# Feed-forward weight loads of 2 MB, with 16 KB rows in pairs of neighbouring slots

**Profiler page.** One profiled execution on the slowest core, in us unless ns is written; L12 is line 12 of the kernel. 1 busy time (PEld: TensorE's weight loads), 2 busy tenths in 40 slices (PEclk: granted clock), 3 DMA queues, 4 the chain that ended last, 5 costly groups with the idle time before them and its releaser, 6 DMA issues.

```text
span 616.0 us, 6273 instructions; the slowest of 8 cores (605.5 to 616.0 us)
## 1 busy us (share of the span) xinstructions
PE 543.6 (88%) x2474; PEld 289.4 (47%) x2474; DVE 181.6 (29%) x286; ACT 187.3 (30%) x311; POOL 47.7 (8%) x67
## 2 busy tenths in 40 slices
PE   4999999999999999999989999999877676775665
PEld 3887566666766657654644444443222121231211
DVE  3595525649554484644422000000000000000000
ACT  5572647665643574423321111010100010000000
POOL 1122001001211020123002000000000000000000
PEclk9888998999999999999989988889999999999999
DMA  7999999997788799989999999999999999999995
GB/s 234 330 327 349 342 331 307 350 325 282 260 267 309 266 338 327 349 301 328 324 348 340 331 348 347 328 340 337 340 347 341 345 332 326 353 349 346 328 349 180
DMA packets 29525, 198.71 MB, mean 323 GB/s; under 512 B 3336, under 2 KB 4232, under 8 KB 6328
## 3 DMA queue, kind: packets, MB, share of 16 engines
q1 hardware_dynamic: 28080, 195.31, 93.3%
q0 software_dynamic: 752, 2.27, 1.6%
q10 hardware_dynamic: 664, 0.73, 0.3%
HBM read 197.38 MB, written 0.92 MB: 322 GB/s over the span
## 4 chain that ended last, share of the span: by engine, by line
PE 62%; DMA 31%; ACT 2%; DVE 2%; issue 1%; POOL 1%; SPq 0%; ACTq 0%; DVEq 0%
PE acc L731 26%; DMA raw_R<-in_w_gate_up 11%; PE acc L719 10%; PE acc L720 9%; PE acc L721 9%; DMA raw_X<-in_w_down 6%; DMA raw_X<-in_w_gate_up 5%; DMA raw_R<-in_w_down 5%; DMA gxw<-in_gate_x_w 2%; PE acc L744 2%; DMA raw_R<-in_w_in 1%; DVE w_lo_R L1618 1%; PE aux L750 1%; PE aux L806 1%; POOL rs L576 1%
## 5 line engine op out<-in xcount | busy, mean ns | idle before, releaser
L731 PE MATMUL acc<-raw_R,x2T 128*64 128x512 f32 x552 | 133.9, 621 | 23.8 <-DMA raw_R<-in_w_gate_up 23.4
L1618 DVE TENSOR_TENSOR w_lo_R<-raw_R,w_hi 128x1024 fp32r<-128x1024 f32 x61 | 75.8, 1256 | 67.6 <-ACT w_hi L1235 67.5
L731 PEld LDWEIGHTS acc<-raw_R,x2T 128*64 128x64 f32 x552 | 39.0, 141 | 104.4 <-issue 69.7
L719 PE MATMUL acc<-w_hi,xT 128*128 128x512 f32 x188 | 78.6, 418 | 1.6 <-DVE xT L1260 1.3
L720 PE MATMUL acc<-w_lo_R,xT 128*128 128x512 f32 x188 | 75.7, 403 | 0.0
L721 PE MATMUL acc<-w_hi,xT 128*128 128x512 f32 x188 | 75.6, 402 | 0.0
L1235 ACT ACTIVATE w_hi<-raw_R 128x1024 fp32r<-128x1024 f32 x61 | 62.8, 1051 | 25.9 <-DMA raw_R<-in_w_in 15.0
L1590 DVE TENSOR_TENSOR hT<-gate,acc 128x256 f32<-128x256 f32 x11 | 4.6, 421 | 214.9 <-ACT gate L1207 214.9
L1202 ACT ACTIVATE accs<-acc,rs 128x512 f32<-128x512 f32 x22 | 15.1, 687 | 135.2 <-PE acc L731 129.9
L719 PEld LDWEIGHTS acc<-w_hi,xT 128*128 128x128 f32 x188 | 36.8, 196 | 18.5 <-issue 7.8
L731 PE MATMUL acc<-raw_R,hT 128*64 128x512 f32 x128 | 31.2, 603 | 14.2 <-DMA raw_R<-in_w_down 14.2
(11 more groups left out here) (223 smaller groups left out, 512.5 us busy)
## 6 DMA issues: line engine op xcount, KB each, us to landing
raw_R<-in_w_gate_up SPq DMA_DIRECT2D x65, 1024.0 KB, 31.8
raw_R<-in_w_in SPq DMA_DIRECT2D x37, 1024.0 KB, 23.1
raw_X<-in_w_gate_up SPq DMA_DIRECT2D x15, 1024.0 KB, 32.9
raw_R<-in_w_down SPq DMA_DIRECT2D x15, 1024.0 KB, 32.7
raw_R<-in_w_out SPq DMA_DIRECT2D x14, 1024.0 KB, 8.8
raw_W<-in_w_gate_up SPq DMA_DIRECT2D x8, 1024.0 KB, 33.7
raw_R<-in_xk_w SPq DMA_DIRECT2D x4, 1024.0 KB, 10.2
raw_R<-in_xq_w SPq DMA_DIRECT2D x4, 1024.0 KB, 15.3
```

The source lines that it names most:

```text
L719: pe.matmul(to, x_h, hi[:, k, :], start=first, stop=False)
L731: mm = pe.matmul(bank(g)[k * T:(k + 1) * T, :], stationary(g, tiles[n]), raw_of(c)[:, k, :], start=i == 0, stop=n >= len(tiles) - KT)
L1618: dve.tensor_tensor(lo_of(w), raw_of(w), w_hi[:, n % RING].bitcast(F32), ALU.subtract).then_inc(lo_ready, KT)
```

**Starting point.**

- median of 3 runs: 616.29 us
- profiled execution, span of the slowest core: 616.0 us
- spans of the 8 cores: 605.5 to 616.0 us
- TensorE busy: 543.6 us (88%)
- VectorE busy: 181.6 us (29%)
- ScalarE busy: 187.3 us (30%)
- moved by DMA: 198.71 MB, mean 323 GB/s
- loads of `w_gate_up`, issue to landing (median of the largest group): 31.8 us
- loads of `w_down`, the same: 32.7 us

**Reference program.**

```python
x = x + jnp.concatenate([o_attn, o_rnn], axis=-1) @ w_out[l]
x = x + memory_cross_attention(rmsnorm(x, xattn_norm[l]), mem, mem_norm[l], xq_w[l], xk_w[l],
                               xv_w[l], xq_norm[l], xk_norm[l], xo_w[l])
g, u = jnp.split(rmsnorm(x, ffn_norm[l]) @ w_gate_up[l], 2, axis=-1)   # 2048 x 11264
x = x + (jax.nn.silu(g) * u) @ w_down[l]                               # 5632 x 2048
```

**Patch.** The loads of the gate and up groups from the third pair on, and of the first 40 of the 44 row tiles of each `w_down` group, become 2 MB each: eight row tiles, 16 KB in one row for each partition. Each goes into a set of two slots that lie next to one another; there are 11 such sets of 22 of the slots. A load waits until both slots of its set are used up, and signals once for all of its four chunks. The host lays the weights out to match, in inputs of their own.

```diff
+JOINED = 2
+LONG = 2 * JOINED
+SHORT_PAIRS = 2
+LONG_TILES = KF // (KT * LONG) * KT * LONG
...
-    GROUPS[f"g{_j}"] = ("w_gate_up", _j * NB, ALL)
-    GROUPS[f"u{_j}"] = ("w_gate_up", FF + _j * NB, ALL)
+    _in, _n, _at = ("w_gate_up", SHORT_PAIRS, _j) if _j < SHORT_PAIRS else ("w_gate_up_long", PAIRS - SHORT_PAIRS, _j - SHORT_PAIRS)
+    GROUPS[f"g{_j}"] = (_in, _at * NB, ALL)
+    GROUPS[f"u{_j}"] = (_in, (_n + _at) * NB, ALL)
...
+SETS = [("R7", "R1"), ("R2", "R3"), ("R4", "R5"), ("R6", "R0"), ("R8", "R9"), ("X0", "X1"), ("X2", "X3"), ("W0", "W1"),
+        ("R11", "R12"), ("R16", "R10"), ("R14", "R15")]
...
+def is_long(c):
+
+    g, i = ORDER[c]
+    return GROUPS[g][0] == "w_gate_up_long" or (g[0] == "d" and KT * i < LONG_TILES)
+
+
 def pair_of(c):
-    return ORDER[c][0], ORDER[c][1] // 2
+    g, i = ORDER[c]
+    return (g, "long", i // LONG) if is_long(c) else (g, i // 2)
...
+def _take_set(until, tenant):
+
+    opens = {s: (c, before) for c, s, before in _open}
+    n = min(range(len(SETS)), key=lambda n: max(opens[s][0] for s in SETS[n]))
+    assert all(opens[s][1] is not None or s in ("W0", "W1", "X0") for s in SETS[n])
+    before = max(opens[s][0] for s in SETS[n])
+    _open[:] = [o for o in _open if o[1] not in SETS[n]] + [(until, s, tenant) for s in SETS[n]]
+    return f"J{n}", before
...
-        SLOT[_b], AFTER[_c] = _take(LAST_OF[_b], LAST_OF[_b])
+        SLOT[_b], AFTER[_c] = (_take_set if is_long(_c) else _take)(LAST_OF[_b], LAST_OF[_b])
...
+        raw |= {f"J{n}": at(PLACES[s[0]], f"raw_J{n}", [P, KT * LONG, NB]) for n, s in enumerate(SETS)}
...
-                n = col0 // NB * (ROWS[weight] // (2 * KT * P)) + tiles[KT * i] // (2 * KT)
+                if g[0] == "d":
+                    weight = "w_down_long" if is_long(c) else "w_down"
+                deep, row0 = KT * LONG if is_long(c) else 2 * KT, LONG_TILES if weight == "w_down" else 0
+                n = col0 // NB * (ROWS[weight] // (deep * P)) + (tiles[KT * i] - row0) // deep
...
-    def blocks(a):
+    def blocks(a, deep=2 * KT):
 
         k, n = a.shape
-        return np.ascontiguousarray(a.reshape(k // (2 * KT * P), 2 * KT, P, n // NB, NB).transpose(3, 0, 2, 1, 4).reshape(-1, P, 2 * KT * NB))
+        return np.ascontiguousarray(a.reshape(k // (deep * P), deep, P, n // NB, NB).transpose(3, 0, 2, 1, 4).reshape(-1, P, deep * NB))
```

More of the change, by code:

```diff
@@ L78 @@
 WIDE = ["xr0", "xr1", "k0", "k1", "v0", "v1", "xk", "xv"]
-ROWS = {"w_in": D, "w_out": D, "xk_w": D, "xq_w": D, "xv_w": D, "xo_w": XH * XD, "w_gate_up": D, "w_down": FF}
+ROWS = {"w_in": D, "w_out": D, "xk_w": D, "xq_w": D, "xv_w": D, "xo_w": XH * XD, "w_gate_up": D, "w_gate_up_long": D,
+        "w_down": FF - LONG_TILES * P, "w_down_long": LONG_TILES * P}
 def chunks(g):
@@ L435, in half_of @@
         def half_of(c):
-            h = ORDER[c][1] % 2
+            h = ORDER[c][1] % (LONG if is_long(c) else 2)
             return 1 - h if pair_of(c) == pair_of(0) else h
@@ L1646 @@
     onehot[:, :ROW - 1] = t5_onehot()[:, :ROW - 1]
-    common = {n: blocks(a[n][0]) for n in ("w_in", "w_out", "xk_w", "xq_w", "xv_w", "xo_w", "w_gate_up")}
+    common = {n: blocks(a[n][0]) for n in ("w_in", "w_out", "xk_w", "xq_w", "xv_w", "xo_w")}
+    gate_up, cut = a["w_gate_up"][0].reshape(D, 2, FF), SHORT_PAIRS * NB
+    common |= {"w_gate_up": blocks(gate_up[:, :, :cut].reshape(D, -1)), "w_gate_up_long": blocks(gate_up[:, :, cut:].reshape(D, -1), KT * LONG)}
     common |= {"cols": np.ascontiguousarray(np.concatenate([columns(x) for x in vectors], axis=1)), "onehot": onehot,
@@ L1650 @@
     common |= {n: np.ascontiguousarray(a[n][0].transpose(1, 0, 2)) for n in ("gate_a_w", "gate_x_w")}
-    downs = [blocks(a["w_down"][0][:, e * DOUT:(e + 1) * DOUT]) for e in range(SHARES)]
+    downs = []
+    for e in range(SHARES):
+        down = a["w_down"][0][:, e * DOUT:(e + 1) * DOUT]
+        downs.append({"w_down_long": blocks(down[:LONG_TILES * P], KT * LONG), "w_down": blocks(down[LONG_TILES * P:])})
     first = a["w_in"][0][:KT * P, GROUPS["xr0"][1]:GROUPS["xr0"][1] + NB].reshape(KT, P, NB).transpose(1, 0, 2)
@@ L1662 @@
         share[:, e] = 1.0
-        maps = common | {"x": tiles(window), "valid": valid, "share": share, "w_down": downs[e]}
+        maps = common | {"x": tiles(window), "valid": valid, "share": share} | downs[e]
         x = maps.pop("x")
```

**Forecast.** The prediction took the kernel to wait for weights from about 430 us on, with DMA engines always busy from 280 us. It summed 616.3 - 1 (rate) - 1 (end) = 614 us, range 601 to 619 us.

**After the run.** Change in run time: +0.63%.

The changed kernel takes 620.06 us (median of 8 runs) beside 616.72 us for the kernel before (8 runs). The ratio is 1.0063, with a 95% interval of 1.0039 to 1.0087: by this ratio slower by 3.9 us, between 2.4 and 5.4 us, which is clear of noise but within 2%. (The two medians, taken over all runs, differ by 3.3 us.) Disturbed runs, in which the cores of a die run at a lower clock, are left out of the ratio.

A forecast was written before the change was run, and what follows sets the result against it.

The forecast's parts named there:

- the end: After the last weight byte: TensorE's remaining matmuls end 2.5 us behind it instead of 3.68 us, minus 1 us.
- The opening of slots: Issue of long loads: two slots open together, so about 2 us later, but the queue stays filled, 0 us.
- The rate: DMA rate of the gate, up and down loads in packets twice as long: 0 to 1% higher, minus 0 to 3 us.
- The rival: DMA ceiling is each engine's own, with a fixed part per packet: rate up 4.5%, about 603 us; over 2% faster, chance 0.2.

**Why the prediction was wrong.**

The forecast was 614 us, 2 us faster than before, with a range of 601 to 619 us. The kernel took 620.06 us, 3.9 us slower (2.4 to 5.4 us) than the kernel before.

**The main cause, and the largest single part, is the late start on the last 2 MB of weights.** The matmuls of a load can start only when all of it has landed. With 1 MB loads TensorE mostly had 4 or 16 matmuls left when its last wait ended; with 2 MB loads it has 24. The time from the last byte to the end of a core went from 6.1 us to 7.9 us (medians of the eight cores), which is 1.8 us of the 3.9 us. On the slowest core of the two profiled executions it went from 6.2 us to 9.2 us. That such a wait is enough by itself was shown without any change of transfers: the kernel before, with only one added wait that makes TensorE wait for two 1 MB loads together at that place, had a ratio of 1.0054 (1.0011 to 1.0098) and 9.4 us from the last byte to the end. With long loads in the last group alone the ratio was 1.0049 (1.0024 to 1.0074). With long loads everywhere but in the last group it was 0.9997 (0.9963 to 1.0031). One result does not fit so well: with only the very last 2 MB load split in two, the end was as short as before, and the kernel was still at 1.0039 (1.0007 to 1.0070).

**The step that failed: the end.** The prediction put TensorE's end 3.68 us behind the last byte for the kernel before and 2.5 us for the changed one, and took a gain of 1 us. The second number was about right in its parts: 24 matmuls take 5.39 us at full clock, forecast 5.6 us. The first was misread. The 3.68 us stand behind the last wait in the chain, not behind the last byte. On the slowest core of the kernel before that wait ended at 607.71 us, while the last weight packet ended at 609.9 us; the matmuls ended at 611.43 us, 1.5 us behind it. On core 1 this distance is 1.5 us before (602.94 less 601.4) and 3.1 us after (607.01 less 603.9). So the term was a loss of 1.6 to 1.8 us, where a gain of 1 us was forecast. The two ends had been measured from different points.

**The opening of slots was also mis-sized.** The prediction said that a load would go out about 2 us later and that 8 us of queued transfers would cover it, so 0 us. It took no account of the change of stage there: the first set opens only with a slot that is held until the end of the first output group of cross-attention. The first long load went out 6.4 to 9.1 us behind the load ahead of it, before 0.5 us. On one core the DMA share fell to 0.04 and 0.45 in two stretches of 2 us. The 7 MB around the first long loads took 21.67 us (mean of the eight cores) and before 20.34 us, so the hole is about 1.3 us where 0 us was forecast. Three experiments in which slots open in pairs from the third pair of groups on gave 21.4, 21.9 and 22.4 us, and two in which they do not 20.3 and 20.4 us. It differs from core to core: core 0 of the changed kernel lost about 4 us there, core 1 nothing. That the hole is there is shown; what it costs at the end of the kernel is not, as no run isolated it. The kernel with only the last load split has it and was slower; the kernel with the whole last group in 1 MB loads has it too and was not (at most 1.9 us).

**The rate gained nothing.** The forecast was 0 to 1% more; from 440 to 590 us the cores moved a mean of 342 GB/s before and 338 GB/s after. The rival, that a fixed part for each packet is saved, so that a 16 KB packet takes 735 ns and the time falls to 603 us, is refuted: the packets took 775 ns. The engine time for each 8 KB was 382 ns before and 387 ns after; but on another chip it was 383 ns with 45 of 46 long loads, 383 ns in the kernel before with one joint wait, and 386 ns with 8 KB packets in the new layout. In the profiled execution of the changed kernel even the unchanged loads between 100 and 300 us took 384 ns, before 380 ns, so part of the 387 ns belongs to that execution. On a third chip the kernel with long loads in the last group alone took 384 ns, and the one with long loads everywhere else 385 ns. So long packets cost about 1 ns of 384 at most, and short ones in the new layout about 3 ns.

**What stays open.** 1.8 us at the end and 1.3 us of the hole are 3.1 us, within the measured 2.4 to 5.4 us. The rest may be the lower clock at the end (on three cores, the slowest among them, the granted clock over the last 6 us of matmuls was 0.81; on the other five it was 1.00) or the slightly lower rate, which the experiments with long packets do not show. The runs do not tell these apart. The kernel in which every long load was made of two 1 MB transfers and awaited as one had a ratio of 1.0105, and 1.0022 with each half awaited by itself: the joint waits cost more there than the 1.8 us at the end, and why was not settled.

**What to carry to other kernels.**

Where a kernel ends on a stream of weights, what counts is how much work waits for the last landing: keep the last loads small, or give their halves a signal each, however large the loads of the bulk are. When two ends are compared, measure both from the last byte and not from the last wait in the chain. Before slots are joined, look up when each of the two opens: the set opens with the later one, and at a change of stage that can be several microseconds (here 6 to 9), more than the queue held.

**What the runs showed of the hardware.**

- In this stream a packet of 16 KB had no advantage over one of 8 KB. The median was 636 ns against 309 ns, and the mean 775 ns against 382 ns in the kernel before. The 8 KB packet's mean lies 73 ns above its median and the 16 KB packet's 140 ns, so what lengthens packets seems to grow with their bytes.
- How far SyncE has issued ahead is not limited in bytes. The time to landing was 33 us with 8 KB packets (also for the halves of long loads), which at 341 GB/s is 11 MB in flight, and 61 us with 16 KB packets, which at 338 GB/s is 21 MB of the 23 MB of slots. By an estimate from these figures, 1,370 and 1,260 packets were in flight. The runs do not tell whether the number of packets is the limit, as 21 MB is also nearly all that the slots hold.
- With one joint wait added to the kernel before, a pause of TensorE of 3 us ahead of the last 24 matmuls came with a granted clock of 0.63 and 0.80 behind it, and they took 7.08 us instead of 5.39 us. Seven of eight cores showed a lower clock there; one kept 1.00 behind a pause of 3.7 us.
- Where TensorE waits for loads most of the time, one wait for 2 MB in place of two for 1 MB came with a lower granted clock. From 440 to 580 us it was 0.78 to 0.92 on the eight cores of the changed kernel and 0.97 to 1.00 before. With the same long loads cut into halves that were awaited each by itself it was 0.97 to 1.00. The first core of each of the three (the columns are window, busy times of the engines, granted clock, DMA share, GB/s; changed, before, halves awaited each):

```profile
440.00:580.00 140.00, 102.97 (x442) 39.38 (x444) 2.10 (x5) 8.71 (x15) 0.00 (x0) 0.91 1.00 339
...
440.00:580.00 140.00, 103.23 (x466) 35.65 (x464) 2.54 (x6) 8.70 (x15) 0.00 (x0) 0.98 1.00 342
...
440.00:580.00 140.00, 98.32 (x452) 34.03 (x454) 2.54 (x6) 8.27 (x15) 0.00 (x0) 1.00 1.00 340
```
